# Two MLPs in seven products per block: the products in another order, and the sums of weight quarters moved from POOL to DVE

### What is the reference?

```python
def sq_relu_mlp(h, w_up, w_down):
    return jnp.square(jax.nn.relu(h @ w_up)) @ w_down

for l in range(DEPTH):                      # DEPTH = 2
    h = rmsnorm(x, norm1[l])
    ...                                     # short convolution (l = 0) or attention (l = 1)
    x = x + y
    x = x + sq_relu_mlp(rmsnorm(x, norm2[l]), w_up[l], w_down[l])
```

### What does the change do?

The seven products of a unit come in another order (the tables `a_part`, `b_part` and `term_target`), and so do the hidden sums, the splits, the copies and the waits. The three products that are copied are now numbers 0, 1 and 4 (before 4, 5 and 6), and the first product of a unit waits for the three copies of the unit before. The high parts 4 to 6 of the first unit's weights are made once PE has gone through six of eight chunks of the last up unit, and all seven weights of the first unit are split by DVE ahead of the last relu. The last relu's two pieces are swapped. The four weight sums of a unit are made by DVE (`sums`, `sums_4`); POOL only adds the copies. The attention and row stages wait for the last copies.

```diff
-def pe_tile(pe, st, hi, lo, chunks, cols, m_set, slot, k_wait=None):
+def pe_tile(pe, st, hi, lo, chunks, cols, m_set, slot, k_wait=None, used=None):
...
+        if k == used:
+            ins.then_inc(st.w_used, 1)
     ins.then_inc(st.acc_ready, 1)
...
 def term_target(i):
 
-    return ((1, 1), (1, 1), (1, 1), (1, 1), (0, 0), (1, 0), (0, 1))[i]
+    return ((1, 1), (1, 1), (0, 0), (0, 1), (1, 1), (1, 1), (1, 0))[i]
+
+
+def copy_target(i):
+
+    return {0: (0, 0), 1: (1, 0), 4: (0, 1)}[i]
+
+
+def term_copy(st, j, i):
+
+    if i == 1 and j == 0:
+        return st.r[:, 0, 0:HT]
+    return {0: st.r[:, 2, 0:HT], 1: st.r[:, 2, HT:2 * HT], 4: st.r[:, 3, 0:HT]}[i]
+
+
+COPY_NUMBER = {0: 1, 1: 2, 4: 3}
+ADDED_NUMBER = {1: 1, 0: 2, 4: 3}
 
 
 def a_part(st, slot, i):
 
     raw = [st.raw[:, slot, n * 256:(n + 1) * 256] for n in range(4)]
-    return (raw[0], st.s1[:, :], raw[2], st.s2[:, :], raw[1], raw[3], raw[1])[i]
+    return (raw[0], st.s1[:, :], raw[1], raw[1], raw[2], st.s2[:, :], raw[3])[i]
 
 
 def b_part(st, p, i):
 
     a, b = st.r[:, 2 * p, :], st.r[:, 2 * p + 1, :]
-    return (a[:, 0:HT], st.t1[:, :], a[:, HT:2 * HT], st.t2[:, :], b[:, 0:HT], st.t1[:, :], b[:, HT:2 * HT])[i]
-
-
-def term_copy(st, i):
-
-    return (st.r[:, 2, 0:HT], st.r[:, 2, HT:2 * HT], st.r[:, 3, 0:HT])[i]
+    return (a[:, 0:HT], st.t1[:, :], b[:, 0:HT], b[:, HT:2 * HT], a[:, HT:2 * HT], st.t2[:, :], st.t1[:, :])[i]
 
 
 def pe_mlp(pe, st, u0, m0, n0, stage, norm):
 
     def product(s, j, i):
-        m, first = s * MLP_M + m0, j == 0
         term = j * PRODUCTS + i
-        if i < PRODUCTS - 1:
-            pe.wait_ge(st.c_lo, s * 24 + (24 * n0 + 6 * j + i + 1))
-        else:
+        if i in (0, 2, 4):
+            pe.wait_ge(st.c_lo, s * 24 + (24 * n0 + 6 * j + i + 2))
+        elif i == 6:
             pe.wait_ge(st.w_split, s * MLP_U + (u0 + 4 + j + 1))
-        if first and i == 0:
-            pe.wait_ge(st.acc_free, s * MLP_M + (m0 + 3))
-        elif first and i < 4:
-            pe.wait_ge(st.acc_free, s * MLP_M + (m0 + 4))
-        else:
+        if j == 0 and i < 2:
+            pe.wait_ge(st.acc_free, s * MLP_M + (m0 + 3 + i))
+        elif i == 0:
+            pe.wait_ge(st.copied, s * 12 + (12 * n0 + 3 * j))
+        elif i == 2 and j:
+            pe.wait_ge(st.acc_free, s * MLP_M + (m0 + 4 + PRODUCTS * j))
+        elif i == 4:
+            pe.wait_ge(st.copied, s * 12 + (12 * n0 + 3 * j + 2))
+        elif i == 6:
             pe.wait_ge(st.acc_free, s * MLP_M + (m0 + 4 + term - 3))
-        if i >= 4:
-            pe.wait_ge(st.copied, s * 12 + (12 * n0 + 3 * j + i - 3))
         for k in range(2):
-            if first:
-                pe.wait_ge(st.b_lo, s * 2 * PRODUCTS + (2 * PRODUCTS * n0 + PRODUCTS * k + i + 1))
...
+            if j == 0 and not first:
+                pe.wait_ge(st.copied, s * 12 + 12 * n0)
             pe_unit(pe, st, s * MLP_U + (u0 + j), s * MLP_M + (m0 + j), j % 2, stage if first and j == 0 else None,
-                    x=(st.mhi, st.mlo), lag=1 if first or j >= 2 else 2)
+                    x=(st.mhi, st.mlo), lag=1 if first or j >= 2 else 2, used=5 if j == 3 else None)
...
+    def square_half(s, half):
+        if half == 0:
+            act.wait_ge(st.r_half, s + (n0 + 1))
+        else:
+            act.wait_ge(st.acc_free, s * MLP_M + (m0 + 4))
+        r = st.r[:, 3, half * HT:(half + 1) * HT]
+        act.activation(r, r, ACT.Square).then_inc(st.sq_ready, 1)
 
     def hidden(s, p, i):
-        if i in (0, 4, 6):
-            act.wait_ge(st.sq_ready, s * 5 + (5 * n0 + (2 * p + 1 if i == 0 else 2 + 3 * p)))
+        if i in (0, 2, 3):
+            act.wait_ge(st.sq_ready, s * 5 + (5 * n0 + {0: 2 * p + 1, 2: 2 * p + 2, 3: 3 * p + 2}[i]))
         else:
-            act.wait_ge(st.t_sum, s * 8 + (8 * n0 + 4 * p + {1: 1, 2: 2, 3: 3, 5: 4}[i]))
+            act.wait_ge(st.t_sum, s * 8 + (8 * n0 + 4 * p + {1: 1, 4: 2, 5: 3, 6: 4}[i]))
         act.activation(st.bh[i][:, p, :], b_part(st, p, i), ACT.Copy).then_inc(st.b_hi, 1)
 
     def weights(s, j, i):
         u, slot = s * MLP_U + (u0 + 4 + j), j % 2
         if j:
             act.wait_ge(st.acc_ready, s * MLP_M + (m0 + 4 + PRODUCTS * (j - 1) + i + 1))
+        elif i < 4:
+            act.wait_ge(st.acc_ready, s * MLP_M + (m0 + 3))
         else:
-            act.wait_ge(st.acc_ready, s * MLP_M + (m0 + (3 if i < 4 else 4)))
-        if i in (0, 4, 5):
+            act.wait_ge(st.w_used, s + (n0 + 1))
+        if i in (0, 2, 6):
             act.wait_ge(st.w_raw[slot], (u - slot) * 8 + 16)
         else:
-            act.wait_ge(st.s_sum, s * 16 + (16 * n0 + 4 * j + {1: 1, 2: 2, 3: 3, 6: 4}[i]))
+            act.wait_ge(st.s_sum, s * 16 + (16 * n0 + 4 * j + {1: 1, 4: 2, 5: 3, 3: 4}[i]))
         act.activation(st.chi[:, i, :], a_part(st, slot, i), ACT.Copy).then_inc(
             st.c_hi if i < PRODUCTS - 1 else st.w_hi, 1)
 
@@ -509,11 +530,11 @@
         term = j * PRODUCTS + i
         act.wait_ge(st.acc_free, s * MLP_M + (m0 + 4 + term + 1))
         if j:
-            act.wait_ge(st.added, s * 12 + (12 * n0 + 3 * (j - 1) + i + 1))
-        else:
-            act.wait_ge(st.b_lo, s * 2 * PRODUCTS + (2 * PRODUCTS * n0 + PRODUCTS + 1 + 2 * i))
-        act.activation(term_copy(st, i).rearrange("p (n t) -> p n t", t=QT), st.terms[term % 4], ACT.Copy).then_inc(
-            st.copied, 1)
+            act.wait_ge(st.added, s * 12 + (12 * n0 + 3 * (j - 1) + ADDED_NUMBER[i]))
+        elif i != 1:
+            act.wait_ge(st.b_lo, s * 2 * PRODUCTS + (2 * PRODUCTS * n0 + PRODUCTS + (1 if i == 0 else PRODUCTS)))
+        act.activation(term_copy(st, j, i).rearrange("p (n t) -> p n t", t=QT), st.terms[term % 4],
+                       ACT.Copy).then_inc(st.copied, 1)
 
...
-        for i in range(4):
+        for i in range(3):
             weights(s, 0, i)
         hidden(s, 1, 1)
-        square(s, 3)
+        for i in range(3, PRODUCTS):
+            weights(s, 0, i)
+        square_half(s, 0)
         hidden(s, 1, 2)
+        square_half(s, 1)
         hidden(s, 1, 3)
         copy(s, 0, 0)
-        weights(s, 0, 4)
         hidden(s, 1, 4)
         copy(s, 0, 1)
         hidden(s, 1, 5)
-        weights(s, 0, 5)
+        weights(s, 1, 0)
         hidden(s, 1, 6)
-        weights(s, 0, 6)
-        copy(s, 0, 2)
+        weights(s, 1, 1)
+        weights(s, 1, 2)
         for j in range(4):
-            for i in range(PRODUCTS):
+            for i in range(3 if j == 0 else 0, PRODUCTS):
                 if j < 3:
                     weights(s, j + 1, i)
                 elif not last and i == 3:
                     act_split_w(act, st, s * MLP_U + (u0 + MLP_U), 0, s * MLP_M + (m0 + MLP_M - 3))
-                if j and i < 3:
+                if i in COPY_NUMBER:
                     copy(s, j, i)
...
         dve.wait_ge(st.acc_ready, s * MLP_M + (m0 + j + 1))
+        if j == 2 and not (isinstance(s, int) and s == 0):
+            dve.wait_ge(st.added, s * 12 + 12 * n0)
         r, acc, rs = three(st.r[:, j, :]), st.acc[:, 3 * (j % 2):3 * (j % 2) + 3, 0:PIECE], three(st.rs)
         if j == 3:
-            dve.scalar_tensor_tensor(out=r[:, 1:3, :], in0=acc[:, 1:3, :], scalar=0.0, in1=rs[:, 1:3, :],
+            dve.scalar_tensor_tensor(out=r[:, 0:2, :], in0=acc[:, 0:2, :], scalar=0.0, in1=rs[:, 0:2, :],
                                      op0=ALU.max, op1=ALU.mult).then_inc(st.r_half, 1)
-            r, acc, rs = r[:, 0:1, :], acc[:, 0:1, :], rs[:, 0:1, :]
+            r, acc, rs = r[:, 2:3, :], acc[:, 2:3, :], rs[:, 2:3, :]
         dve.scalar_tensor_tensor(out=r, in0=acc, scalar=0.0, in1=rs, op0=ALU.max, op1=ALU.mult).then_inc(
             st.acc_free, 1)
 
-    def differences(s, p, which):
-        b11, t1, b12, t2, b21, _, b22 = (b_part(st, p, i) for i in range(PRODUCTS))
-        count = s * 8 + (8 * n0 + 4 * p)
+    def difference(s, p, which):
+        b11, t1, b21, b22, b12, t2, _ = (b_part(st, p, i) for i in range(PRODUCTS))
         if which == 1:
             dve.wait_ge(st.sq_ready, s * 5 + (5 * n0 + 2 * p + 1))
             dve.tensor_tensor(t1, b12, b11, ALU.subtract).then_inc(st.t_sum, 1)
-        elif which == 2:
-            dve.wait_ge(st.sq_ready, s * 5 + (5 * n0 + 2 + 2 * p))
+        elif which == 3:
+            dve.wait_ge(st.sq_ready, s * 5 + (5 * n0 + 2 + 3 * p))
             dve.wait_ge(st.t_sum, s * 8 + (8 * n0 + 4 * p + 1))
             dve.tensor_tensor(b12, b22, b12, ALU.subtract).then_inc(st.t_sum, 1)
+        elif which == 2:
             dve.tensor_tensor(t2, b22, t1, ALU.subtract).then_inc(st.t_sum, 1)
         else:
-            dve.wait_ge(st.sq_ready, s * 5 + (5 * n0 + 2 + 3 * p))
             dve.wait_ge(st.t_sum, s * 8 + (8 * n0 + 4 * p + 3))
             dve.wait_ge(st.b_lo, s * 2 * PRODUCTS + (2 * PRODUCTS * n0 + PRODUCTS * p + 2))
             dve.tensor_tensor(t1, t2, b21, ALU.subtract).then_inc(st.t_sum, 1)
@@ -620,22 +643,43 @@
```

(155 more changed lines are left out.)

### What did one profiled run look like?

The page is one execution under the profiler, slowest core; times in us unless marked ns, Lnnn a source line. Parts: engine busy times, 40 slices in busy tenths (PEclk is TensorE's granted clock), DMA queues, the critical chain, the costliest instruction groups (busy, mean ns, idle before and its releaser), DMA issues. The chain is left out here.

```text
span 3245.3 us, 53748 instructions
## 1 busy us (share of the span) xinstructions
PE 2959.5 (91%) x19675; PEld 2805.6 (86%) x19675; DVE 1905.0 (59%) x3014; ACT 1172.6 (36%) x2420; POOL 963.0 (30%) x884
## 2 busy tenths in 40 slices
PE   7999999999999987998888888888899999999998
PEld 7999989989999986998777677775798998999998
DVE  6333266675566765447557676773627566755667
ACT  3001033333333333333356555563513333333333
POOL 3222333332223323000144333332243233322233
PEclk9999999999999998999879999998999999999999
DMA  3111101111111102410100000003111111111112
GB/s 120 39 46 39 47 26 53 46 39 37 34 52 45 45 26 73 146 63 27 54 1 1 1 1 1 1 21 87 68 60 33 40 53 45 37 36 38 52 45 75
DMA packets 52729, 142.11 MB, mean 44 GB/s; under 512 B 8618, under 2 KB 23850, under 8 KB 51242
## 3 DMA queue, kind: packets, MB, share of 16 engines
q1 hardware_dynamic: 52586, 140.22, 13.6%
HBM read 125.53 MB, written 18.73 MB: 44 GB/s over the span
## 5 line engine op out<-in xcount | busy, mean ns | idle before, releaser
L732 POOL TENSOR_TENSOR x<-x,r 128x544 f32<-128x544 f32 x192 | 264.8, 1387 | 639.7 <-ACT r L515 635.5
L456 PE MATMUL acc<-bh,chi 128*128 128x272 f32 x1344 | 305.5, 310 | 97.8 <-DVE clo L620 73.6
L119 PE MATMUL acc<-mhi,whi 128*128 128x364 f32 x1536 | 343.0, 332 | 10.7 <-DVE mlo L183 10.7
L119 PE MATMUL acc<-mhi,wlo 128*128 128x364 f32 x1536 | 340.5, 330 | 0.0
L119 PE MATMUL acc<-mlo,whi 128*128 128x364 f32 x1536 | 340.3, 330 | 0.0
L456 PEld LDWEIGHTS acc<-bh,chi 128*128 128x128 f32 x1344 | 224.6, 201 | 121.0 <-issue 85.6
L1730 POOL TENSOR_SCALAR p<-p,coef,gates 128x640 f32<-128x640 f32 (+7 forms) x256 | 198.6, 782 | 378.9 <-DVE coef L1896 378.3
L456 PE MATMUL acc<-bl,chi 128*128 128x272 f32 x1344 | 292.7, 301 | 0.0
L456 PE MATMUL acc<-bh,clo 128*128 128x272 f32 x1344 | 292.5, 301 | 0.0
L119 PEld LDWEIGHTS acc<-mhi,whi 128*128 128x128 f32 x1536 | 268.2, 189 | 12.7 <-issue 10.2
L101 ACT ACTIVATE whi<-raw 128x1024 fp32r<-128x1024 f32 x104 | 109.8, 1055 | 460.2 <-PE acc L119 402.7
(11 more groups left out here) (247 smaller groups left out, 6797.3 us busy)
## 6 DMA issues: line engine op xcount, KB each, us to landing
raw<-in_w_units_dram SPq DMA_DIRECT2D x168, 512.0 KB, 3.6
rraw<-in_w_rows_dram SPq DMA_DIRECT2D x9, 1024.0 KB, 5.1
x<-in_xT_dram SPq DMA_DIRECT2D x8, 546.0 KB, 7.7
x_spill<-x SPq DMA_DIRECT2D x1, 4368.0 KB, 15.5
x<-x_spill SPq DMA_DIRECT2D x8, 546.0 KB, 4.8
out_yT_dram<-x SPq DMA_DIRECT2D x8, 546.0 KB
cc<-in_cmp_pool_dram SPq DMA_DIRECT2D x16, 256.0 KB, 2.9
out_s_win_dram<-in_cache_win_dram SPq DMA_DIRECT2D x1, 3968.0 KB
```

Of the source, the lines that this page charges most:

```text
L119: ins = pe.matmul(st.acc[:, 3 * m_set + n, 0:PIECE], w[:, slot, c:c + P], h[:, k, n * PIECE:(n + 1) * PIECE], start=(k == 0 and n_pass == ...
L456: ins = pe.matmul(st.terms[term % 4][:, n, :], w[:, i, k * P:(k + 1) * P], h[:, k, n * QT:(n + 1) * QT], start=(k == 0 and n_pass == 0), s ...
L732: pool.tensor_tensor(x, x, term_copy(st, i), ALU.add).then_inc(st.added, 1)
```

### How fast was the old version?

| | |
|---|---|
| measured, median of 3 | 3242.76 us |
| the profiled execution, its own time | 3247.13 us |
| its span | 3245.3 us |
| PE busy | 2959.5 us (91%) |
| DVE busy | 1905.0 us (59%) |
| ACT busy | 1172.6 us (36%) |
| POOL busy | 963.0 us (30%) |
| mean granted TensorE clock | 0.948 |

### Did it help?

The edit saved 0.78% of the run time.

The changed kernel takes 3218.55 us (median of 5 runs, 3215.77 to 3226.75) beside 3246.91 us for the kernel before (median of 5, 3241.06 to 3251.19): a ratio of 0.9922, with a 95% interval of 0.9902 to 0.9942. That is 28 us faster (19 to 32 us by the interval), where 53 us were forecast. The profiled execution took 3215.77 us, its span is 3214.0 us, the mean granted clock 0.956 (before 0.948).

A forecast was written before the change was run, and what follows sets the result against it. PE was taken to bound the kernel in both MLPs, idling 73.6 us for DVE's late low weight parts. Near 4 us per join, less 0.7 us per slice, gave 16 x 3.3 = 53 us: 3190 us, range 3140 to 3240 us.

The forecast's parts named there:

- The join: Each slice's eighth down product: 5 to 6.5 us late instead of 9.8, against 10.5 us of PE work; gain near 4.
- terms of work: Operations queued on DVE ahead of the eighth product, plus one ACT copy: 13.2 us against 10.5 us of PE work.
- from lateness to gain: At each slice's eighth product, 5 to 6.5 us late instead of 9.8 was taken as a gain near 4 us.
- The steady term: In the steady units DVE carries 10.2 us against PE's 10.5 us and just fits; 0.7 us per slice off for waits.
- The way to the other side: Steady units: DVE's four more sums cost 4.5 us per slice, kernel about 3251 us; slower by over 0.2% had chance 0.10.

### Why the prediction had the direction right and the size twice too large

**The main cause of the outcome.** The new order starts the eighth down product of each slice 4.2 us sooner (16.18 us after the first, before 20.35), and 3.05 us of this is given back in the rest of the slice (34.9 us instead of 31.85), so that a slice goes from 100.06 only to 98.9 us. About 2.1 us of what is given back is TensorE's lower clock behind a wait of 4.7 us at the eighth product: ten pairs of matmuls take 4.69 us there instead of 2.6 us. The other 0.9 us are two waits at the first products of the third and fourth units, with their restarts. With the wait at the unit's first product narrowed to what its buffer needs, and nothing else altered, the wait of 4.7 us broke into gaps of 1.67, 1.30 and 0.58 us, the granted clock stayed at 1.00 where it was 0.52, the slice took 96.4 us and the kernel 3186.6 us, 57 us less than the kernel before beside it. How much of that is the clock's alone is only bounded by what two kernels show: with the sums on POOL, seven more slow pairs made a slice 1.1 us longer, while with the fifth product's copy moved ahead, slices with and without a slow spell both took 96.7 us, since DVE set the pace there.

**The join was sized well.** It was forecast that the eighth product comes 5 to 6.5 us late instead of 9.8 us, a gain near 4 us, because it now waits for three copies and DVE's queue ahead of the last copied product is long. It comes 16.18 - 10.5 = 5.7 us late, the gain is 4.2 us, and the releaser is that copy (76.0 us in 16 waits). Moving just that add and copy ahead of the next unit's weight sums and splits gave 3190.4 us, so the queue was the cause. That the sum met the place so well is partly luck. Its terms of work, written as 13.2 us, add to 13.06 us; 3 us were put down for stretching by POOL, and 1.7 us were measured (a difference of hidden quarters of 1.89 us where others take 0.71 us, a weight split of 0.95 us where others take 0.41 us). The other 1.4 us were DVE's waits and the hand-overs between engines, which had no term.

**The step that failed is the one from lateness to gain.** The prediction took the fall in lateness as the gain of the join. In the kernel before, the spell of half clock lay ahead of the eighth product and was hidden behind DVE's queue (the product came at 20.35 us whether the clock from 17 to 21 us was 0.60 or 0.89), and the 21 products from it on ran without loss: 31.85 us. In the changed kernel the long wait stands directly at the eighth product, so the half clock comes behind it, where PE sets the pace and outside the quantity that was compared. No term of the sum had it; by the starts of PE's matmuls it is 2.1 us in each of 16 slices, 34 us. PE's idle time over the whole span did not fall at all (285.8 us before, 287.1 us after). The forecast had also read a pair at the lower clock as 0.82 us instead of 0.41 us: that is the first pair behind a wait, the further ones start 0.45 us apart instead of 0.25 us. The Trainium skill, "TensorE: Matmul & The Clock Gate", section "What's actually happening", calls the throttled state the default one, which activity releases. By that rule a long gap can be paid twice, and the trace agrees: 4.7 us of idle, then 2.1 us of slowness.

**The steady term was nearly right.** 0.7 us per slice was taken off for waits in the later units, and 0.9 us was measured. DVE did carry four more sums per unit; they take 0.34 us each from start to start, as estimated. With the four sums on POOL and the rest as changed, the kernel took 3214.2 us, against 3218.6 us: the move of the sums brings nothing in the new order, and delays the eighth product by 0.65 us.

**What the prediction did not see in the move.** Taken alone, in the old order, the sums' move made the kernel 3220.4 us, as much as the whole change. POOL's sums had stretched DVE's splits in the old join to 1.25 and 0.95 us from 0.72 and 0.41 us. The two halves of the change, 0.9903 for the order alone and 0.9928 for the move alone, do not add (0.9922 together). Both shorten the same thing, DVE's queue ahead of the eighth product: in the old order the move takes 1.6 us of stretching out of it and its sums fall into time in which DVE waited; in the new order the splits there are as long with the sums on POOL, and DVE's four sums of 0.34 us replace 0.9 us of a wait for POOL's fourth sum (1.37 us with POOL, 0.48 us without).

**The sum with what was measured.** Sixteen slices at 4.2 - 3.05 = 1.15 us are 18 us; the two MLPs show 9.0 and 8.4 us outside the slice at which the rows begin. That slice gained 11.0 us and the rows behind it lost 6.6 us, in all four kernels of the new order alike (66 to 68 us, and 316 to 319 us, against 78.1 and 310.5 us); this was in no term of the forecast. The remaining 9.5 us of the 31 us between the two profiled spans lie in stages that the change does not touch, and no cause is known for them. Why the rows lose 6.6 us was not tried.

The time, 3218.6 us, lies in the forecast range of 3140 to 3240 us; the likeliest time, 3190 us, was 28 us too low. The way to the other side, DVE falling behind PE by 1.5 us in each of three later units, did not occur: the two waits there are 0.25 and 0.46 us.

### What carries over to other kernels?

When a stall is moved and not removed, count to a point behind it where both kernels run freely again, and add the spell of lower clock wherever PE and not its feeder sets the pace. A wait that covers more than its buffer needs (three copies, where the buffer's last reader was one add) cost 2.5 us per slice here, once the order had put the late copy last. Two changes that relieve the same stall should be tried singly, since their gains need not add.

### What did the runs show of the hardware that was not expected?

- The granted clock did not go by the sum of a join's idle time: with gaps of 0.28, 1.67, 1.30 and 0.58 us (3.8 us) it was 1.00 in six slices of six; with 0.27 and 3.08 us (3.4 us) it was 1.00 in two and fell to the lower level, 1.2 GHz, in four; with 0.28 and 4.09 us, and with 0.29 and 4.74 us, it fell in all six.
- The slow spell behind one and the same gap of 4.1 us lasted seven pairs in one slice and fourteen in another of the same run.
- A weight split of DVE (128x256) takes 0.41 to 0.43 us alone; beside a POOL operation most took 0.94 to 1.46 us, the longest 2.6 us. POOL's add of 128x544, else 1.35 us, took 1.76 us in the new join. DVE's add of a product, which reads one operand from PSUM, took 0.71 to 0.73 us with and without a POOL operation beside it, in all six traces.
